# Gate tiles beside the triangular solve, convolution tiles in the recurrence chunks, the query norm's sum on VectorE, head 0's attention amid the query tiles

**Profiler page.** How to read it: one execution, slowest core, us unless ns; L and a number is a source line. 1 busy time by engine, 2 the same in 40 slices (tenths; PEclk the granted TensorE clock), 3 DMA queues, 4 the chain that set the end, 5 groups by cost and what they waited for, 6 DMA issues and landing times. The chain is left out here.

```text
span 1234.8 us, 19459 instructions
## 1 busy us (share of the span) xinstructions
PE 1154.1 (93%) x7916; PEld 918.1 (74%) x7916; DVE 774.6 (63%) x1178; ACT 606.5 (49%) x915; POOL 77.3 (6%) x135
## 2 busy tenths in 40 slices
PE   6999999999889999998999999889699999999983
PEld 6987777777667777775778878758587777888862
DVE  2136666665857765565765433333568899998877
ACT  4237667652113333334443332243547788888862
POOL 1000000000021111120000000000030000000012
PEclk9999999999989999999999999999899999999997
DMA  9573466567944555544735422300389999999965
GB/s 288 148 231 113 148 213 184 148 207 220 239 140 108 143 129 154 143 136 164 278 118 166 157 68 86 119 18 1 110 270 384 398 399 397 400 400 397 401 259 189
DMA packets 239900, 255.28 MB, mean 207 GB/s; under 512 B 52359, under 2 KB 178465, under 8 KB 237953
## 3 DMA queue, kind: packets, MB, share of 16 engines
q1 hardware_dynamic: 233044, 235.08, 57.4%
q0 software_dynamic: 5760, 14.17, 3.4%
q10 hardware_dynamic: 1005, 4.76, 1.6%
HBM read 212.52 MB, written 41.46 MB: 206 GB/s over the span
## 5 line engine op out<-in xcount | busy, mean ns | idle before, releaser
L240 PE MATMUL bank<-xn_hi,w_hi 128*128 128x512 f32 (+1 forms) x664 | 281.0, 423 | 5.5 <-DVE conv_y L964 4.9
L242 PE MATMUL bank<-xn_hi,w_lo 128*128 128x512 f32 (+1 forms) x664 | 262.0, 395 | 0.0
L241 PE MATMUL bank<-xn_lo,w_hi 128*128 128x512 f32 (+1 forms) x664 | 260.6, 392 | 0.0
L235 DVE TENSOR_TENSOR w_lo<-raw,w_hi 128x1024 fp32r<-128x1024 f32 x106 | 129.8, 1225 | 167.3 <-ACT w_hi L223 166.7
L223 ACT ACTIVATE w_hi<-raw 128x1024 fp32r<-128x1024 f32 x106 | 111.4, 1052 | 110.3 <-PE bank L242 100.4
L240 PEld LDWEIGHTS bank<-xn_hi,w_hi 128*128 128x128 f32 (+1 forms) x664 | 125.4, 189 | 42.5 <-issue 7.6
L241 PEld LDWEIGHTS bank<-xn_lo,w_hi 128*128 128x128 f32 (+1 forms) x664 | 125.5, 189 | 31.1 <-issue 6.9
L242 PEld LDWEIGHTS bank<-xn_hi,w_lo 128*128 128x128 f32 (+1 forms) x664 | 125.1, 188 | 28.7
L1162 DVE TENSOR_TENSOR xn_lo<-piece,xn_hi 128x1024 fp32r<-128x1024 f32 x76 | 88.8, 1219 | 4.9 <-ACT xn_hi L1157 4.9
L1157 ACT ACTIVATE xn_hi<-piece 128x1024 fp32r<-128x1024 f32 x76 | 77.1, 1066 | 20.0 <-DMA piece<-in_w_e_up 9.7
L1762 PE MATMUL bank<-xn_hi,x_hi 128*128 128x512 f32 x188 | 75.7, 402 | 6.6 <-DVE xn_lo L1162 6.6
(11 more groups left out here) (369 smaller groups left out, 1971.2 us busy)
## 6 DMA issues: line engine op xcount, KB each, us to landing
raw<-in_w_in SPq DMA_DIRECT2D x66, 512.0 KB, 4.0
piece<-in_w_e_up SPq DMA_DIRECT2D x11, 2048.0 KB, 20.6
piece<-in_w_e_gate SPq DMA_DIRECT2D x9, 2048.0 KB, 18.0
piece<-in_w_e_down SPq DMA_DIRECT2D x9, 2048.0 KB, 20.5
rkv<-in_w_e_gate SPq DMA_DIRECT2D x7, 2048.0 KB, 17.9
rkv<-in_w_e_down SPq DMA_DIRECT2D x7, 2048.0 KB, 20.5
rkv<-in_w_e_up SPq DMA_DIRECT2D x5, 2048.0 KB, 22.0
raw<-in_wkv_mem SPq DMA_DIRECT2D x16, 512.0 KB, 4.4
```

The costliest lines, as they stand in the source:

```text
L235: ops.tensor_tensor(w_lo[:, u % RING, :, 0:wide], raw[:, n % RAWS, :, 0:wide], w_hi[:, u % RING, :, 0:wide].bitcast(F32), ALU.subtract).th ...
L240: nc.tensor.matmul(out[0:wide, :], w_hi[:, n, k, 0:wide], hi[:, k, :], start=first, stop=False)
L241: nc.tensor.matmul(out[0:wide, :], w_hi[:, n, k, 0:wide], lo[:, k, :], start=False, stop=False)
L242: return nc.tensor.matmul(out[0:wide, :], w_lo[:, n, k, 0:wide], hi[:, k, :], start=False, stop=end)
```

**Timings so far.**

| | before |
|---|---|
| time, median of 3 | 1236.99 us (1236.53 to 1241.01) |
| the profiled execution | 1236.75 us, span 1234.8 us |
| TensorE busy (PE) | 1154.1 us, 93% |
| VectorE busy (DVE) | 774.6 us, 63% |
| ScalarE busy (ACT) | 606.5 us, 49% |
| granted TensorE clock, mean | 0.978 |
| 290 to 345 us (solve): PE / DVE / ACT busy | 50.08 / 43.42 / 11.11 of 55 us, clock 0.97, DMA share 0.90 |
| 345 to 378 us (end of the solve, first chunk) | 27.36 / 18.55 / 8.16 of 33 us, clock 0.90, DMA share 0.40 |
| 400 to 450 us (chunks) | 50.00 / 34.91 / 15.18 of 50 us, clock 1.00 |
| 738 to 760 us (query tiles) | 22.00 / 8.33 / 6.70 of 22 us, clock 1.00 |
| 772 to 800 us (query tiles, attention) | 24.73 / 10.68 / 8.23 of 28 us, clock 0.94 |
| 800 to 820 us (attention) | 17.39 / 9.64 / 8.56 of 20 us, clock 0.91 |

**Reference program.**

```python
p = rms_norm(x) @ w_in                      # 1024 x 8480: RWKV columns, convolution columns, gate columns
y = wkv7_scan(r, decay, k, v, -kk, kk * aa) # 16 heads x 64
y_a = (head_norm(y) + bonus) * og
cx, cb, cc = conv_cols                      # each 1024 wide
y_b = cb * causal_dwconv(cc * cx, conv_w)   # three taps
g_a, g_b = sigmoid(gate_cols + gate_b)      # each 1024 wide
x = x + (g_a * (y_a @ w_br_a) + g_b * (y_b @ w_br_b)) @ w_mix_out
# cross-attention into 256 memory tokens, 4 heads x 256
q = rms_norm(x) @ wq;  k, v = split(rms_norm(mem) @ wkv)
x = x + softmax(q k^T / 16) v @ wo
# then a mixture of experts, top 2 of 16, and a last norm
```

**Modification.** Thirteen gate tiles become the first fillers (two ahead of the solve stage's eleven, which are all gate tiles now), and all 24 convolution tiles follow in the chunks, then three gate tiles. The solve's products go to the convolution's buffer instead of the gates'. The pace at which VectorE puts weight splits between solve steps is set anew. The query norm's squares are summed on VectorE, with one matmul for the mean instead of eight. Head 0's scores come after query tile 4, with maxima and exponentials after tile 5 and the normalisation after tile 6; head 1's scores come after tile 6. Four of the eight steps of the first output tile stand ahead of the last head's values.

```diff
+        GATES_AHEAD = 13
+        UNITS += [(w_in, GATE0 + n * P, P) for n in range(GATES_AHEAD)]
         for j in range(PAIRS):
             UNITS += [(w_in, CONV0 + q * D + j * P, P) for q in (0, 2, 1)]
-        UNITS += [(w_in, GATE0 + n * P, P) for n in range(2 * KT)]
+        UNITS += [(w_in, GATE0 + n * P, P) for n in range(GATES_AHEAD, 2 * KT)]
...
+            def gate_of(f):
+                return f if f < GATES_AHEAD else f - CONVS if f >= GATES_AHEAD + CONVS else None
...
-                STEP, TILE = 200, 5500
+                STEP, TILE = 200, 5000
...
-                    pr = prod.rearrange("p a t -> p (a t)")[:, 0:2 * left * later].rearrange("p (h j t) -> p h j t", h=2, j=left)
+                    pr = conv_y[:, 0:2 * left * later].rearrange("p (h j t) -> p h j t", h=2, j=left)
...
                     if posted < BEFORE - 1 and work >= TILE * (posted - DONE):
-                        work += 2200
+                        work += 1250
                         post(posted)
                         ahead(posted)
...
                     if ks[0] == 0:
                         before = f - 2
-                        if before >= CONVS:
-                            pe.wait_ge(gate_ok, before - CONVS + 1)
+                        n = gate_of(before)
+                        if n is None:
+                            j, q = divmod(before - GATES_AHEAD, 3)
+                            pe.wait_ge((cx_ok, cu_ok, yb_ok)[q], j + 1)
                         elif before >= DONE:
-                            pe.wait_ge((cx_ok, cu_ok, yb_ok)[before % 3], before // 3 + 1)
+                            pe.wait_ge(gate_ok, n + 1)
...
-                pe.wait_ge(yb_ok, 1)
+                pe.wait_ge(gate_ok, DONE)
...
+            def score_bank(h, n):
+                return bank[6 + n if h == 0 else 2 * (h % 2) + n]
...
-                def mean_square(j):
-                    pe.wait_ge(S["x_sq_ok"], j + 1)
-                    nc.tensor.matmul(bank[6][:, :], mean_ones[:, :], square[:, j % 3, :], start=(j == 0), stop=(j == KT - 1)).then_inc(S["ms_mm"], 1)
...
                 for j in range(KT):
                     product(MIX + j, br_hi, br_lo, S["m_lo_ok"])
-                    if j >= 2:
-                        mean_square(j - 2)
                 product(WQ, act_hi, act_lo, S["hq_lo_ok"])
-                mean_square(KT - 2)
-                mean_square(KT - 1)
-                for j in range(1, KT):
-                    product(WQ + j, act_hi, act_lo, S["hq_lo_ok"])
+                pe.wait_ge(S["sum_ok"], KT - 1)
+                nc.tensor.matmul(bank[6][:, :], mean_ones[:, :], square[:, 2, :], start=True, stop=True).then_inc(S["ms_mm"], 1)
...
-                pe.wait_ge(S["kv_in"], 16)
-                score(0)
-                score(1)
+                for j in range(1, KT):
+                    product(WQ + j, act_hi, act_lo, S["hq_lo_ok"])
+                    if j == 4:
+                        score(0)
+                    if j == 6:
+                        score(1)
+                pe.wait_ge(S["out_ok"], WO)
                 for h in range(MH):
                     turn_probs(h)
                     if h + 2 < MH:
                         score(h + 2)
+                    if h == MH - 1:
+                        product(WO, act_hi, act_lo, S["o_lo_ok"], range(4))
                     values(h)
...
-                soft(0)
+                for j in range(KT):
+                    ahead(WQ + j)
+                    if j == 5:
+                        soft(0)
...
+                    if j >= 1:
+                        dve.wait_ge(S["x_sq_ok"], j + 1)
+                        if j >= 2:
+                            dve.wait_ge(S["sum_ok"], j - 1)
+                        nc.vector.tensor_tensor(square[:, 2, :], square[:, 2, :], square[:, j % 2, :], ALU.add).then_inc(S["sum_ok"], 1)
...
+                    nc.vector.tensor_tensor(qT[:, j, :], out_bank(WQ + j)[:, :], rstd, ALU.mult).then_inc(S["out_ok"], 1)
+                    if j == 5:
+                        maxima(0)
+                    if j == 6:
+                        normalise(0)
```

More of the change, by code:

```diff
@@ L760, in build_trunk @@
             gate = a.sb("gate", [P, 2, T])
-            prod = gate[:, :, :]
             (clear, rows_in, turned, tt_in0, tt_in1, q_mm, q_ok, u_mm, u_ok, s_mm, s_added, s_ok, y_mm, y_ok) = map(
@@ L816, in store @@
                 def store(f):
[L817 to L820, removed]
+                    n = gate_of(f)
+                    if n is None:
+                        j, q = divmod(f - GATES_AHEAD, 3)
+                        if q == 2:
+                            sp.wait_ge(yb_ok, j + 1)
+                            sp.dma_start(yb_scr[:, j, :], conv_y[:, :]).then_inc(yb_out, 16)
                     else:
-                        n = f - CONVS
                         sp.wait_ge(gate_ok, n + 1)
@@ L887, in post @@
                 def post(f):
-                    if f >= CONVS:
-                        n = f - CONVS
+                    n = gate_of(f)
+                    if n is not None:
                         act.wait_ge(used, made(f))
@@ L894, in post @@
                         return
-                    j, q = divmod(f, 3)
+                    j, q = divmod(f - GATES_AHEAD, 3)
                     if q == 0:
@@ L945, in post @@
                 def post(f):
-                    if f >= CONVS:
+                    if gate_of(f) is not None:
                         return
-                    j, q = divmod(f, 3)
+                    j, q = divmod(f - GATES_AHEAD, 3)
                     if q == 1:
@@ L1187, in build_trunk @@
             names = ("og_in bonus_in x_in kv_in yb_hi_ok yb_lo_ok mean_mm centred sq_ok var_mm ln_ok exp_ok scaled with_bonus gated ya_hi_ok ya_lo_ok "
-                     "out_ok prod_ok merged_ok m_hi_ok m_lo_ok hq_hi_ok hq_lo_ok x_sq_ok ms_mm ms_ln rstd_ok s_mm max_ok nmax_ok p_exp inv_ok p_ok p_T pT_ok "
+                     "sum_ok out_ok prod_ok merged_ok m_hi_ok m_lo_ok hq_hi_ok hq_lo_ok x_sq_ok ms_mm ms_ln rstd_ok s_mm max_ok nmax_ok p_exp inv_ok p_ok p_T pT_ok "
                      "o_mm o_hi_ok o_lo_ok rw_in rw_ok rb_in g_in x_T tok_ok psq_ok hn_ok logit_mm pool_step consts_ok").split()
@@ L1261, in variance, with product @@
                     nc.tensor.matmul(bank[6 + j % 2][:, :], head_ones[:, :], square[:, j % 3, :], start=True, stop=True).then_inc(S["var_mm"], 1)
-                def mean_square(j):
-                    pe.wait_ge(S["x_sq_ok"], j + 1)
-                    nc.tensor.matmul(bank[6][:, :], mean_ones[:, :], square[:, j % 3, :], start=(j == 0), stop=(j == KT - 1)).then_inc(S["ms_mm"], 1)
-                def product(t, hi, lo, lo_ok):
+                def product(t, hi, lo, lo_ok, ks=range(KT)):
                     first = t % KT == 0
[L1269 to L1274, removed]
+                    if ks[0] == 0:
+                        pe.wait_ge(split_lo, DENSE + t + 1)
+                        if t >= 6:
+                            pe.wait_ge(S["out_ok"], t - 5)
+                        else:
+                            pe.wait_ge(S["centred"], t + 1)
+                    for k in ks:
                         if first:
@@ L1283, in product @@
                         last = three(DENSE + t, out_bank(t), hi, lo, k, k == 0, k == KT - 1)
-                    last.then_inc(used, 1)
+                    if ks[-1] == KT - 1:
+                        last.then_inc(used, 1)
                 for j in range(KT):
@@ L1294, in _ @@
                     product(MIX + j, br_hi, br_lo, S["m_lo_ok"])
-                    if j >= 2:
-                        mean_square(j - 2)
                 product(WQ, act_hi, act_lo, S["hq_lo_ok"])
-                mean_square(KT - 2)
-                mean_square(KT - 1)
-                for j in range(1, KT):
-                    product(WQ + j, act_hi, act_lo, S["hq_lo_ok"])
+                pe.wait_ge(S["sum_ok"], KT - 1)
+                nc.tensor.matmul(bank[6][:, :], mean_ones[:, :], square[:, 2, :], start=True, stop=True).then_inc(S["ms_mm"], 1)
                 def score(h):
-                    pe.wait_ge(S["out_ok"], WQ + min(2 * h + 2, KT) if h >= 1 else WO)
+                    pe.wait_ge(S["out_ok"], WQ + 2 * h + 2)
+                    if h == 0:
+                        pe.wait_ge(S["kv_in"], 16)
+                        pe.wait_ge(S["ms_ln"], 1)
                     if h >= 2:
@@ L1308, in score @@
                     for i in range(TT):
-                        to = bank[2 * (h % 2) + i // 2][:, (i % 2) * MEM:(i % 2 + 1) * MEM]
+                        to = score_bank(h, i // 2)[:, (i % 2) * MEM:(i % 2 + 1) * MEM]
                         for k in range(2):
@@ L1359, in _ @@
                 for j in range(KT):
-                    product(WO + j, act_hi, act_lo, S["o_lo_ok"])
+                    product(WO + j, act_hi, act_lo, S["o_lo_ok"], range(4, KT) if j == 0 else range(KT))
                     if j >= 1:
@@ L1412, in _ @@
```

(24 more changed lines are left out.)

**Effect.** The edit cost 1.2% of the run time.

The changed kernel takes 1253.57 us (median of four, 1249.26 to 1254.96) against 1237.9 us for the kernel before: ratio 1.0117, 95% interval 1.0084 to 1.015. It is slower, by about 15 us.

What follows compares the result with a forecast made beforehand. TensorE was taken to set the time, with gains only where it waits or drops work. Terms 14 + 0 + 5.6 + 2.5 = 22 us gave 1215 us, range 1208 to 1224.

Steps and rivals of the forecast that it cites:

- the norm's sum: Query norm: seven of eight mean matmuls go, 6.0 us, less a wait of about 0.4 for VectorE's last sum: 5.6 us.
- head 0's part: Attention: 2.40 us before the first turn go, first values wait about 2 us, output product four steps ahead: 2.5 us.
- the first term: Solve stage: 13 us from TensorE's waits gone plus about 1 us from the slower first chunks, 14 us.
- A gate tile asks nothing of VectorE but its weight split: Solve stage: gate tiles need only weight splits from VectorE, so eleven tiles of 5.47 us of matmuls could run through.
- TensorE should no longer wait: 13 us: Solve stage: eleven tiles end at 344.3 and VectorE near 340, against chunk 0's start at 357.51, winning 13 us.
- The forecast's own sum for VectorE: Solve stage: solve steps of about 32 us and nine splits of about 10, from 292.5, end near 340.
- Convolution tiles in every chunk should cost nothing: Chunks: the third chunk holds two convolution tiles and takes 14.88 us without a wait, so convolutions in all chunks cost 0.
- The first two chunks, slower than the later ones, should give back 1 us: First chunks: 32.9 us for two against 14.88 for the next, should give back about 1 us more.
- The rival named in the prediction: Chunks: each convolution group, 2.9 us on VectorE, delays the chain; twelve chunks lose 35 us, about 1250 us; slower, chance 0.03.
- the forecast's 344.3: Solve stage: the time at which the eleven tiles could end, in us, at 5.47 us of matmuls a tile.
- the 284.1 assumed: Solve stage: the time, in us, at which the eleven tiles were taken to begin.

**Why the prediction was wrong.**

The forecast was 1215 us, 1208 to 1224, a gain of 22 us from four terms: 14 us in the stage of the triangular solve, nothing in the chunks, 5.6 us by the norm's sum and 2.5 us by head 0's part. The kernel became about 15 us slower, 1253.57 against 1237.9 us.

**The step that failed** is in the first term: "A gate tile asks nothing of VectorE but its weight split", and with that "TensorE should no longer wait: 13 us". It looked at what a gate tile asks of VectorE and left out what it asks of its buffer. A gate tile is written by ScalarE into one of two buffers, and the store that frees the buffer stood in SyncE's queue behind a weight load which itself waited, over VectorE's split and ScalarE's high part, for the next tile's sigmoid. ScalarE spent 64.1 us on such stores, TensorE waited 16.6 us for the gates in nine places, and each tile took 8.65 us instead of 5.47. Chunk 0 began 14.2 us later instead of 13 us earlier, and the first chunk was longer by 5.9 us, mainly as its copy on VectorE stood behind the last two splits of the same ring (4.7 us). **This ring is the main cause of the measured outcome.** Putting each store ahead of the load in the queue, with no other edit, brought the kernel from 1253.57 to 1223.76 us (from 1.0117 to 0.9864 of the kernel before) and the 16.6 us to 0.5; four gate buffers instead of two, with the queue unchanged, brought it to 1225.05 us.

The trace of the kernel before held a sign of it: from 280 to 620 us ScalarE waited 32.8 us, in three places, for the store of a convolution result.

```profile
ACT conv_y L905 <- DMA yb_scr<-conv_y: 32.8, 3, 12.4
```

A convolution stores once in three tiles and so could bear it; gate tiles store every time. The Trainium skill, Perfetto Trace Analysis, Optimization Strategy under Identifying Performance Opportunities, says that the same gap coming again and again on the engine that should be saturated can mean too few or too small buffers. The traces agree as far as four buffers brought these gaps from 16.6 to 0.4 us; but so did two buffers with another order in the queue, so the buffers were too few only for a store that left 14.4 us late.

The forecast's own sum for VectorE was short too. Solve steps of 32 us and splits of 10, begun at 292.5 us, end at 334.5 and not near 340 as it said; with the stores ahead of the loads the solve ran from 296.06 to 343.14 us, 47.1 us. That is still before chunk 0 at 347.23, so VectorE set no wait there.

**Convolution tiles in every chunk should cost nothing**: right for the chunks with two dense tiles, whose period is 14.85 us against 14.88, and wrong for the chunks with one. I had read one period and applied it to all. Two convolution tiles reached chunks 11 and 12, whose work stood ahead of the next chunk's copies, and the chunks from 11 to 15 took 50.2 instead of 42.7 us. With 11 gate tiles ahead instead of 13, and the stores first, they took 42.15 us.

**The first two chunks, slower than the later ones, should give back 1 us**: not in the changed kernel, where they took 37.3 us. With the stores first, chunk 0 lasted 18.4 us against 16.6 before, with a wait of 1.9 us for the solved matrices, and chunk 1 14.85 against 16.25: 33.2 us together against 32.9, nothing won.

**The norm's sum, 5.6 us, and head 0's part, 2.5 us**: the direction was right and the sum too small. The kernel with only these parts of the change is 10.8 us faster than the kernel before. From the first to the last copy of the merge product it won 4.4 us (49.2 to 44.8), with five of the mean's seven dropped tiles inside, which agrees with 0.87 us a tile; the other two are 1.7. Of the 10.9 us between the traces about 5 are then left for head 0 and the output product, twice the forecast. At least 1.4 us of it is the clock: the third head's values took 5.18 us before and 3.70 after, both behind the same wait of 2.61 us, and the granted clock from 800 to 840 us rose from 0.96 to 1.00. I had left it out.

**The rival named in the prediction**, 35 us lost in the chunks by convolution work on VectorE, didn't happen at that size: it shows as waits in two chunks, and the chunks from 11 to 15 took 7.5 us longer. Its sum counted twelve chunks, but the 24 convolution tiles are eight groups, so 2.9 us each would have been 23 us.

What the new order is worth once both faults are mended: 1228.55 us without it, 1223.76 with the stores first, 1218.3 with 11 gate tiles ahead as well. So it can win 10.3 us of the 14 forecast. Why the rest is missing was not tested. In both kernels with the stores first, chunk 0 started 3 us later than the forecast's 344.3; the stage's first tile had begun 1.7 us (13 gate tiles) and 0.9 us (11) later than the 284.1 assumed.

**What to carry to other kernels.**

When a tile is replaced by one that another engine finishes, ask not only which engine does the work but when its buffer comes free: follow the store to its place in the issuing queue, and see what the transfers in front of it wait for. A store queued behind a load that waits for later work holds its buffer for a whole turn, and here either moving it up the queue or two more buffers took that loss away. A period measured in one kind of chunk holds only for that kind; where a loop has turns with less work to hide behind, read one of those too.

**What the runs showed of the hardware.**

- Transfers ran closer together than the trace of the kernel before suggested: its DMA share of 0.98 at 232 GB/s (320 to 340 us) looked full, yet with the stores ahead the same stretch moved 290 GB/s at a share of 1.12, and TensorE had no gap. A share near 1 was here no proof that the engines could take no more.
- The granted clock fell with short gaps. In the changed kernel the nine waits for the gates, none much longer than 3.0 us, went with a granted clock of 0.91 and 0.83 from 300 to 320 and from 320 to 340 us, against 1.00 and 1.00 with the stores ahead, where TensorE had no gap. By the trace this was no second cost in the solve stage: the sigmoid of tile 6 still waited for a store, until 328.82 us, when TensorE had done even tile 7 (at 327.6 us) with matmuls 0.43 us apart instead of 0.23 in part of it.
